# A hybrid encoder layer on eight cores: opening on two weight sets, with the spatial column sums later

### Which function is being tuned?

```python
p = x @ w_in          # columns [B_A | C_A | H_A (1536 each) | U_B | V_B | GATE_A | GATE_B (1024 each)]
a = b_a * conv3_centred(c_a * h_a)                              # depthwise, 1536 channels
v = layernorm(gelu(v_b))
bb = gelu(u_b) * (einsum('hij,bcjhd->bcihd', w_s, v) + b_s)     # per chunk of 128 tokens, 8 heads
g_a, g_b = sigmoid(gates + b_gate)
mix = (g_a * (a @ w_pa) + g_b * (bb @ w_pb)) @ w_o
x1 = layernorm(ALPHA * x + mix)
x2 = layernorm(ALPHA * x1 + relu(x1 @ w_ff1)**2 @ w_ff2)
```

### Which lines change?

The opening now works on two weight sets, one after the other, each of them two channel blocks (0 and 1, then 2 and 3). The contraction of the first set is split: rows 0 to 3 are summed in the 8 banks, and the sums are copied to SBUF by ScalarE and VectorE in turns. Then the second set goes through all eight rows, and the first set's rows 4 to 7 follow; VectorE adds their sums to those kept in SBUF, and GpSimd multiplies C with H. The pieces of x and weights are cut anew and asked for in this order of use; the B weights of the opening come as two ring blocks (2 and 5) instead of two pieces of their own. The ring slots of both sets are released together after the fourth of eight B products. The column sums are formed at the end of block 6 instead of in block 3, from buffers of the V stage instead of two shared temporaries.

```diff
-PIECES = ((0, 1), (1, 1), (2, 2), (4, 2), (6, 1), (7, 1))
+PIECES = ((0, 1), (1, 1), (2, 1), (3, 1), (4, 2), (6, 2))
+W_PIECES = (((0, 1), (1, 1), (2, 2), (4, 2), (6, 2)), ((0, 2), (2, 2), (4, 2), (6, 2)))
 
 def weight_blocks():
     blocks = []
...
-        w0B = [Buf() for _ in PIECES]
-        w0_sem = [[semaphore(f"w0_{i}"), 0] for i in range(len(PIECES))]
-        wb0B = [Buf() for _ in range(2)]
-        wb0_sem = [[semaphore(f"wb0_{i}"), 0] for i in range(2)]
+        w0B = [[Buf() for _ in p] for p in W_PIECES]
+        w0_sem = [[[semaphore(f"w0_{s}_{i}"), 0] for i in range(len(p))] for s, p in enumerate(W_PIECES)]
+        parB = [Buf() for _ in range(8)]
...
+        def load_w0(s, c):
+            k0, n = W_PIECES[s][c]
             o = (k0 % 4) * 512
-            DMA(pool, ring[:, k0 // 4, o:o + n * 512], w0_d[k0 * 128:(k0 + n) * 128, :].rearrange("(p k) n -> p (k n)", k=n), w0_sem[c], writes=[w0B[c]])
-
-        def load_b0(j):
-            DMA(pool, ring[:, 2, j * 1024:(j + 1) * 1024], wb0_d[j * 128:(j + 1) * 128, :], wb0_sem[j], writes=[wb0B[j]])
+            r0 = s * 1024 + k0 * 128
+            DMA(pool, ring[:, 3 * s + k0 // 4, o:o + n * 512], w0_d[r0:r0 + n * 128, :].rearrange("(p k) n -> p (k n)", k=n), w0_sem[s][c], writes=[w0B[s][c]])
 
         def load_big(i):
             DMA(pool, bigW[:].rearrange("p k n -> p (k n)"), wg_d[i * 128:(i + 1) * 128, :], bigW_sem, writes=[bigWB])
...
-            issued.update((0, 1, 2))
-            for c in range(len(PIECES)):
-                load_w0(c)
-                load_xT(0, c)
+            issued.update((0, 1, 3, 4))
+            for kind, *a in (("w", 0, 0), ("x", 0), ("w", 0, 1), ("x", 1), ("w", 0, 2), ("x", 2), ("x", 3), ("w", 1, 0), ("w", 1, 1),
+                             ("x", 4), ("w", 1, 2), ("x", 5), ("w", 1, 3), ("w", 0, 3), ("w", 0, 4)):
+                if kind == "w":
+                    load_w0(*a)
+                else:
+                    load_xT(0, *a)
             OP(dve, lambda e: e.memset(regP[:, 0:512], 0.0), writes=[warmB])
             OP(act, lambda e: e.activation(out=junk2[:], in_=regP[:, 0:8], func=AF.Copy), reads=[warmB])
             DMA(sp, colv[:], cv_d, sem_cv, writes=[colvB])
             PEG([mm(ps[:, 7, :], regP[:, 0:128], regP[:, 0:512], True, True) for _ in range(N_WARM)],
                 reads=[warmB], writes=[bankB[7]], do_tick=False)
             bankB[7].open = False
-            load_b0(0)
-            load_b0(1)
+            issue(5)
             DMA(pool, xhT[:], xh_d, sem_xh, writes=[xhTB])
-            for i in range(3, NS):
+            for i in (2, 6, 7):
                 issue(i)
             OP(pool, lambda e: e.memset(ones[:], 1.0), writes=[memB])
             OP(pool, lambda e: e.memset(chalf[:], -0.5), writes=[memB])
...
-            DMA(sp, wsf.t[:, 0:1024], wsT_d, wsf.ld, writes=[wsf.B])
-            DMA(sp, bsr.t[:, 0:1024], bs_d.broadcast_to([128, 1024]), bsr.ld, writes=[bsr.B])
+            wsf, bsr = GV[6], GV[7]
+            DMA(sp, wsf.t, wsT_d, rq_ld[6], writes=[wsf.B])
+            DMA(sp, bsr.t, bs_d.broadcast_to([128, 1024]), rq_ld[7], writes=[bsr.B])
 
             def compute():
                 b0 = nb2()
...
         def xh_mm(bx, o, W, cols, kc):
             return mm(ps[:, bx, o:o + 4], W[:, kc % 4, cols], xhT[:, kc * 4:kc * 4 + 4], kc == 0, kc == 7)
 
-        def first_group():
-            slo = ring[:, 0, :].rearrange("p (k n) -> p k n", k=4)
-            shi = ring[:, 1, :].rearrange("p (k n) -> p k n", k=4)
-            hcs = [parts(t4()), parts(t4())]
-            cvs = [t4(), t4()]
+        def first_groups():
+            sets = [[ring[:, 3 * s + i, :].rearrange("p (k n) -> p k n", k=4) for i in range(2)] for s in range(2)]
+            hcs = [parts(t4()) for _ in range(4)]
+            cvs = [GV[4 + (ca + 2) % 4] for ca in range(4)]
+            par = [rq[i // 2][:, (i % 2) * 512:(i % 2 + 1) * 512] for i in range(8)]
             groups = [(j, half, kind) for j in range(2) for half in range(2) for kind in range(2)]
 
-            def part(gi, kcs):
+            def part(s, gi, kcs, first, last):
                 j, half, kind = groups[gi]
-                return [mm(ps[:, gi, :], (slo if kc < 4 else shi)[:, kc % 4, kind * 256 + j * 128:kind * 256 + (j + 1) * 128],
-                           xT[:, kc, half * 512:(half + 1) * 512], kc == 0, kc == 7) for kc in kcs]
-
-            for c in range(len(PIECES) - 1):
-                k0, n = PIECES[c]
+                return [mm(ps[:, gi, :], sets[s][kc // 4][:, kc % 4, kind * 256 + j * 128:kind * 256 + (j + 1) * 128],
+                           xT[:, kc, half * 512:(half + 1) * 512], kc == first, kc == last) for kc in kcs]
+
+            for kc, wp in ((0, 0), (1, 1), (2, 2)):
                 fns = []
-                for kc in range(k0, k0 + n):
+                for gi in range(8):
+                    fns += part(0, gi, [kc], 0, 3)
+                PEG(fns, reads=[w0B[0][wp], xTB[kc]], writes=bankB)
+            for gi in range(8):
+                PEG(part(0, gi, [3], 0, 3), reads=[w0B[0][2], xTB[3]], writes=[bankB[gi]])
+                if gi % 2 == 0:
+                    OP(act, lambda e, gi=gi: e.activation(out=par[gi], in_=ps[:, gi, :], func=AF.Copy), reads=[bankB[gi]], writes=[parB[gi]])
+                else:
+                    OP(dve, lambda e, gi=gi: e.tensor_copy(out=par[gi], in_=ps[:, gi, :]), reads=[bankB[gi]], writes=[parB[gi]])
+            for gi in range(8):
+                PEG(part(1, gi, [0, 1], 0, 7), reads=[w0B[1][0], xTB[0], xTB[1]], writes=[bankB[gi]])
+            for wp, kcs, xp in ((1, (2, 3), (2, 3)), (2, (4, 5), (4,))):
+                fns = []
+                for kc in kcs:
                     for gi in range(8):
-                        fns += part(gi, [kc])
-                PEG(fns, reads=[w0B[c], xTB[c]], writes=bankB)
-            k0, n = PIECES[-1]
+                        fns += part(1, gi, [kc], 0, 7)
+                PEG(fns, reads=[w0B[1][wp]] + [xTB[i] for i in xp], writes=bankB)
             for gi in range(8):
                 j, half, kind = groups[gi]
-                PEG(part(gi, range(k0, k0 + n)), reads=[w0B[-1], xTB[-1]], writes=[bankB[gi]])
+                PEG(part(1, gi, [6, 7], 0, 7), reads=[w0B[1][3], xTB[5]], writes=[bankB[gi]])
                 if kind:
-                    ch_out(gi - 1, gi, half, hcs[j])
-            WB = ring[:, 2, :].rearrange("p (j k n) -> p j k n", j=2, k=8)
-            plan_b = ((0, 0, 0, None), (0, 1, 1, 0), (1, 0, 6, 1), (1, 1, 7, None))
-            for j, half, bbk, hj in plan_b:
+                    ch_out(gi - 1, gi, half, hcs[2 + j])
+            for gi in range(8):
+                j, half, kind = groups[gi]
+                PEG(part(0, gi, [4, 5, 6, 7], 4, 7), reads=[w0B[0][3], w0B[0][4], xTB[4], xTB[5]], writes=[bankB[gi]])
+                hc = hcs[j]
+                o = 1 + half * 512
+                if kind:
+                    OP(dve, lambda e, gi=gi: e.tensor_tensor(out=par[gi], in0=ps[:, gi, :], in1=par[gi], op=ALU.add),
+                       reads=[bankB[gi], parB[gi]], writes=[parB[gi]])
+                    OP(pool, lambda e, gi=gi, hc=hc, o=o: e.tensor_tensor(out=hc.t[:, o:o + 512], in0=hc.t[:, o:o + 512], in1=par[gi], op=ALU.mult),
+                       reads=[parB[gi], hc.H[half]], writes=[hc.H[half]])
+                else:
+                    OP(dve, lambda e, gi=gi, hc=hc, o=o: e.tensor_tensor(out=hc.t[:, o:o + 512], in0=ps[:, gi, :], in1=par[gi], op=ALU.add),
+                       reads=[bankB[gi], parB[gi]], writes=[hc.H[half]])
+            WBs = [blk(2), blk(5)]
+            banks = [0, 1, 2, 3, 6, 7, 0, 1]
+            order = [(ca, half) for ca in (2, 3, 0, 1) for half in range(2)]
+            halos = [2, 3, 0, 1]
+            waiting = {}
+            convd = set()
+            for n, (ca, half) in enumerate(order):
+                s, j = ca // 2, ca % 2
                 hs = slice(half * 512, (half + 1) * 512)
+                bbk = banks[n]
+                WBB, WB = WBs[s]
+                hca = halos[n] if n < 4 else None
+                bx = 4 + n % 2
                 fns = []
                 for kc in range(8):
-                    fns.append(mm(ps[:, bbk, :], WB[:, j, kc, :], xT[:, kc, hs], kc == 0, kc == 7))
-                    if hj is not None:
+                    fns.append(mm(ps[:, bbk, :], WB[:, kc, j * 128:(j + 1) * 128], xT[:, kc, hs], kc == 0, kc == 7))
+                    if hca is not None:
+                        hset, hj = sets[hca // 2], hca % 2
                         for kind in range(2):
                             i = 2 * kc + kind
-                            fns.append(xh_mm(4 + hj, 4 * (i // 8), slo if i % 8 < 4 else shi, slice((i // 8) * 256 + hj * 128, (i // 8) * 256 + (hj + 1) * 128), i % 8))
-                PEG(fns, reads=[wb0B[j]] + xTB + ([xhTB] + w0B if hj is not None else []), writes=[bankB[bbk]] + ([bankB[4 + hj]] if hj is not None else []))
```

(69 more changed lines are left out.)

### What does the profiler show before the change?

How to read it: one execution, slowest core, us unless ns; L and a number is a source line. 1 busy time by engine, 2 the same in 40 slices (tenths; PEclk the granted TensorE clock), 3 DMA queues, 4 the chain that set the end, 5 groups by cost and what they waited for, 6 DMA issues and landing times.

```text
span 1153.5 us, 15223 instructions; the slowest of 8 cores (1148.3 to 1153.5 us)
## 1 busy us (share of the span) xinstructions
PE 1128.1 (98%) x5466; PEld 515.6 (45%) x5466; DVE 516.4 (45%) x725; ACT 260.7 (23%) x417; POOL 140.4 (12%) x257
## 2 busy tenths in 40 slices
PE   7999999999999999999999999999999999999996
PEld 2544444444444444444444444444444444444442
DVE  0545464422248444512188445642222864451347
ACT  1214322211124333100011333221111333320000
POOL 4002200000011110100110121000000101000012
PEclk9999999999999999999999999999999999999998
DMA  9985675354557574764447438553444628444402
GB/s 135 177 137 111 138 137 114 69 82 82 92 82 103 98 122 79 112 119 73 74 89 184 103 87 174 93 95 60 66 72 77 112 37 139 81 74 74 73 37 109
DMA packets 47497, 114.54 MB, mean 99 GB/s; under 512 B 20544, under 2 KB 21056, under 8 KB 46912
## 3 DMA queue, kind: packets, MB, share of 16 engines
q0 software_dynamic: 24624, 88.36, 46.7%
q1 hardware_dynamic: 22800, 25.21, 8.3%
HBM read 189.33 MB, written 8.39 MB: 171 GB/s over the span
## 4 chain that ended last, share of the span: by engine, by line
PE 90%; DMA 5%; DVE 2%; issue 1%; POOL 0%; ACT 0%; DVEq 0%; SPq 0%; POOLq 0%; ACTq 0%
PE ps L261 90%; DMA t<-bsrow 2%; DMA ring<-wblk 2%; DMA regR<-xT 1%; DVE regQ L822 1%; DVE regP L503 0%; DVE t L486 0%; POOL ring L144 0%; DVE t L498 0%; ACT t L482 0%; DVE Cc L466 0%; DVE regQ L824 0%; POOL regR L144 0%; DVE t L488 0%; DVE st L834 0%
## 5 line engine op out<-in xcount | busy, mean ns | idle before, releaser
L261 PE MATMUL ps<-regR,ring 128*128 128x512 bf16 x2944 | 662.6, 380 | 12.2 <-DMA regR<-xT 6.7
L261 PEld LDWEIGHTS ps<-regR,ring 128*128 128x128 bf16 x2944 | 286.0, 98 | 355.3 <-issue 22.5
L261 PE MATMUL ps<-ring,regP 128*128 128x512 bf16 x1024 | 221.3, 379 | 0.0
L144 POOL DMA_DIRECT2D ring<-wblk x145 | 77.8, 541 | 756.0 <-PE ps L261 752.9
L261 PEld LDWEIGHTS ps<-ring,regP 128*128 128x128 bf16 x1024 | 100.2, 98 | 120.8
L261 PE MATMUL ps<-regP,ring 128*128 128x512 bf16 x640 | 148.6, 379 | 0.0
L794 DVE TENSOR_TENSOR regP<-t 128x512 bf16<-128x512 f32 x128 | 87.7, 692 | 117.0 <-ACT t L793 117.0
L793 ACT ACTIVATE t<-ps 128x512 f32<-128x512 f32 x128 | 75.9, 597 | 136.5 <-PE ps L261 125.0
L261 PEld LDWEIGHTS ps<-regP,ring 128*128 128x128 bf16 x640 | 62.6, 98 | 75.5
L832 DVE SCALAR_TENSOR_TENSOR regQ<-regQ,ps 128x512 f32<-128x512 f32 x32 | 22.0, 688 | 132.4 <-PE ps L261 132.2
L497 ACT ACTIVATE t<-ps 128x512 f32<-128x512 f32 x48 | 28.2, 599 | 205.7 <-PE ps L261 194.9
(11 more groups left out here) (58 smaller groups left out, 552.0 us busy)
## 6 DMA issues: line engine op xcount, KB each, us to landing
ring<-wblk POOLq DMA_DIRECT2D x129, 512.0 KB, 7.6
bigW<-wbig POOLq DMA_DIRECT2D x4, 2048.0 KB, 21.8
regQ<-x SPq DMA_DIRECT2D x16, 512.0 KB, 4.9
y<-regQ SPq DMA_DIRECT2D x16, 512.0 KB, 2.7
ring<-wblk POOLq DMA_DIRECT2D x16, 384.0 KB, 9.5
regR<-xT POOLq DMA_DIRECT2D x8, 256.0 KB, 13.0
regR<-xT POOLq DMA_DIRECT2D x4, 512.0 KB, 14.0
t<-ln1g SPq DMA_DIRECT2D x2, 512.0 KB, 7.3
```

Of the source, the lines that this page charges most:

```text
L144: self.items.append(lambda e, out=out, in_=in_, sem=sem: e.dma_start(out=out, in_=in_, transpose=transpose).then_inc(sem, 16))
L261: return lambda e: e.matmul(out, lhsT=l, rhs=r, start=st, stop=sp_)
```

### How fast was the old version?

| what | value |
|---|---|
| time, median and lowest of three runs | 1157.4 us, 1155.27 us |
| profiled execution, its own time | 1155.04 us |
| span of the profiled execution, slowest core | 1153.5 us |
| TensorE (PE) busy | 1128.1 us, 98% |
| VectorE (DVE) busy | 516.4 us, 45% |
| ScalarE (ACT) busy | 260.7 us, 23% |
| GpSimd (POOL) busy | 140.4 us, 12% |
| matmuls of 512 columns (`ring`, `regP`) | 221.3 us over 1024 of them, 0.216 us each |
| copy of one bank by ScalarE | 599 ns |
| product of one bank with SBUF by VectorE | 690 ns |
| share of DMA busy, 40 to 60 us | 1.01 to 1.08 |

### What did the forecast say?

TensorE was taken as the bound, busy 1128.1 of 1153.5 us. Gains of 2.5 us (opening) and 3.6 us (column sums), less perhaps 0.4 us, gave 5.7 us off 1155 to 1157 us: 1150.5 us, range 1145 to 1157.

### What happened to the run time?

New time over old: 0.9982, so close to no change.

The changed kernel takes 1153.93 us (median, 1152.71 to 1155.51) where the kernel before takes 1156.11 us in the same sitting (runs taken side by side). The ratio is 0.9982, with a 95% interval of 0.9976 to 0.9988. The ratios leave out the few executions in which several cores ran at a lower granted clock; the medians count them. That is faster by 2.2 us, where 5.7 us were forecast. Beside the runs of the last sitting the same kernel gave 0.9989 (0.9979 to 0.9998).

A forecast was written before the change was run, and what follows sets the result against it.

The forecast's parts named there:

- The opening: First 21.35 us on TensorE: about 45 matmuls done where the old order had 32, a gain of 2.5 us.
- The column sums: Chain behind the late bias row: 2.0 us of TensorE stall plus about 1.6 us of low clock, gain 3.6 us.
- nothing waits for the sums: Column sums formed two channel blocks later: no wait for them remains, so the whole 3.6 us is gained.
- The halo bank: Cost of the added copies and sums of partial results: perhaps 0.4 us at a halo bank.
- Off the path, since VectorE is half idle: Eight added copies and eight sums on ScalarE, VectorE and GpSimd: claimed not to delay the kernel, save perhaps 0.4 us.
- the sign: Whole kernel: faster, by 5.7 us off 1155 to 1157 us.
- the arrival of the pieces: Opening loads of x and weights: row 2 in at 15.0 us, second set's last at 29.4, first set's rest at 32.6.
- the second set's last rows: End of the new opening: 0.3 us of TensorE waiting for the last pieces, with the second set's last in at 29.4 us.
- The feared waits for later weights: Rival: if load pace falls, TensorE waits at the third pair's weights, clock drops, 1162 us; no separate chance given.

### Why was the prediction right in its sign and wrong in its size?

The change was forecast to take 5.7 us off and took 2.2 us. The main cause of the small gain: the column sums were priced at 3.6 us, from a stall that only the profiled core had. The old opening with only the column sums and their loads moved later reaches 0.9989 of the time before, which is 1.3 us, the same ratio as the whole change in that sitting (the change had 0.9982 in its first). The second cause is that the new opening hands 0.9 of its own 1.4 us back at a PSUM bank. As it stands the opening therefore adds 0.5 us at the mark explained below, and nothing that the times resolve. With its halo products in other banks the change reaches 0.9973 beside those runs; an earlier sitting had 0.9982 for it. Below, the sixth V product means its start on TensorE in the median of eight cores, a mark by which all versions have done the same matmuls.

- **The column sums: 3.6 us forecast, 1.5 us measured at best.** The forecast took 2.0 us of stall and 1.6 us of low clock from the slowest core's profile; this price is the step that failed. Fifteen of sixteen core records have neither: their waits for VectorE at that place are 0 to 1.45 us, with the granted clock at 1.00 behind them (2.4 GHz, the upper level). Nor was that core's stall worth its length in the time. Its V products began 2.9 us behind the median core's, yet its span, 1153.5 us, was only 0.7 us above the next core's, which lost 3.3 us to weight loads.
- **The step left out: what else was waiting at the same place.** The forecast said that two blocks later nothing waits for the sums. With the sums moved and nothing else, the kernel was slower (1.0012, 1.0003 to 1.0022). A weight block landed at 65.9 us, and on four of the eight cores TensorE waited 1.6 to 2.0 us for that one in place of the sums. The sums' 1.8 us of matmuls, which had run while that block was on its way, were added where nothing waits: the sixth V product stayed at 113.3 us. Only with their 1 MB of loads moved out of the stretch of full DMA (share 0.99 to 1.07 from 40 to 80 us) did it gain: 1.5 us at the sixth V product, ratio 0.9989.
- **The opening: 2.5 us forecast, 1.4 us measured.** That is the distance between the old opening with the sums and their loads later (112.5 us) and the new opening with other halo banks (111.1 us). On the profiled core the landing times were forecast well, 15.0 us against 14.48 for the time from which TensorE runs almost without waiting. The baseline was again the profiled core: there the old opening ran through from 21.35 us, but on five of the eight cores it did so from 15.7 to 17.1 us, with 16 matmuls done as in the new opening.
- **The halo bank: 0.4 us forecast, a wait of 1.67 us measured, on every core.** The halo products are the few columns of C and H beside the core's own tokens, and in the new opening the fourth block's write the bank of the second's. "Off the path, since VectorE is half idle" was read from stretches of the old kernel. In the new opening VectorE is busy for 15.5 of 20 us, and that bank is freed by an operation of 0.15 us that stands behind 3.9 us of others in its queue. Queued ahead of two of them, the wait is 0.28 us. The Trainium skill, in "Perfetto Trace Analysis", section "Tensor Engine Instruction (MATMUL, LD_WEIGHTS)", calls VectorE and ScalarE strict FIFO. The trace agrees: on the profiled core the halo product ran at 47.63 us, behind all that was queued before it, though ScalarE had done its copy for it by 44.45 us.
- **What was right:** the sign, the arrival of the pieces, and that the second set's last rows would cost a few tenths on the profiled core (0.3 us forecast, 0.38 measured; up to 1.0 us on the others). The feared waits for later weights, with a time of 1162 us, did not come: in the changed kernel no core waits for a later weight block between 30 and 90 us. The sums' loads had left that stretch, but whether this was the reason was not tried.

With the measured terms, 1.5 us come from the sums and their loads and 1.4 us from the opening, less 0.9 us at the halo bank. That makes the 2.0 us between 114.0 and 112.0 us at the sixth V product by construction, since each term is a difference of two of the four marks; each mark is the median of one execution, with more than 1 us between its earliest and latest core. The time shows 1.3 us in that sitting (ratio 0.9989).

What stays open: the opening alone, with the sums' loads where they were, was not tried. How the gain splits between the two parts when they act together is therefore known in one order only. The gain of the other halo banks in the time, 1.6 us (0.6 to 2.7), rests on one sitting.

### What carries over to other kernels?

Before pricing a stall from the slowest core's profile, read the same place on the other cores: the slowest core may be slowest for another reason, and its stall a chance of that execution. In a stretch bound by loads, ask which load lands next behind the wait that goes, and whether the moved work was filling a gap that stays. When buffers of a pipeline are freed by a short operation, follow the order of its engine's queue, not that engine's busy share.

### What did the runs show that was not expected?

In each of the twenty executions of the changed kernel one core of every neighbouring pair (0 and 1, 2 and 3, 4 and 5, 6 and 7) ends later than the other: by 3.2 to 6.6 us in all 80 pairs, median 4.2. Which one it is changes from execution to execution (the even core in 37 of 80). The spans of the profiled execution, with the granted clock:

```profile
core 0: 1147.1 us, clock 0.997
core 1: 1151.2 us, clock 0.997
core 2: 1150.3 us, clock 0.997
core 3: 1147.0 us, clock 0.997
core 4: 1150.8 us, clock 0.997
core 5: 1147.0 us, clock 0.997
core 6: 1150.5 us, clock 0.995
core 7: 1146.9 us, clock 0.997
```

The late cores are those that wait for weight blocks in the ring, 3.0, 2.5, 2.3 and 2.3 us on cores 1, 2, 4 and 6, most of it between 150 and 400 us; the other four have no such wait. The metric is thus the slowest of four late cores. The Trainium skill, in "HBM Reference", section "Specifications (TRN2)", says that the two cores of a pair share one memory's bandwidth; the pattern by pairs agrees with that, but no run here had one core of a pair idle, so the sharing itself isn't shown.

The time of one kernel also differs between sittings: the kernel before took 1156.11, 1153.25 and 1156.29 us in the three of them, a spread larger than the effect of the change, so that only ratios within a sitting can be compared.
